# Seven small loads packed into two, and one more wide part ahead of the keys' product in each round

## What was changed

Two edits. The seven small loads of the prologue become two tiles, `small` (128 rows: convolution weights, convolution state, a bias column) and `rows_in8` (8 rows: scan starts, valid tokens, biases, the mLSTM maximum); the old names are now views of them. They are issued around the table after unit 0, where the seven came after unit 1. And in `ROUND` the number between `ss` and `kk` goes from 2 to 3; the total of 40 parts stays, so the stretch after the last step (`99`) has one less. In the last round the numbers are halved, rounded up: 1 becomes 2.

```diff
-SMALL = 7
+SMALL = 2
+SMALL_W = TAPS * 3 * H + 3 * H * HALO + 1
+ROWS_W = 2 * T + 2 * TU + 5
...
-ROUND = ["ss", 2, "kk", "trk", 2, "p1", 1, "q1", 2, "p2", 1, "q2", 3, "p3", 1, "q3", "trv", "m_trk", "m_sc", 2,
+ROUND = ["ss", 3, "kk", "trk", 2, "p1", 1, "q1", 2, "p2", 1, "q2", 3, "p3", 1, "q3", "trv", "m_trk", "m_sc", 2,
          "p4", 1, "q4", 3, "p5", 1, "q5", "m_trv", 2, "p6", 1, "q6", "m_num", 2,
          "w0", 1, "s1", 1, "x1", 2, "w1", 1, "s2", 1, "x2", 2, "w2", 1, "o", 1, "st", 1, "m_st", 2, "ms", "m_tro", 99]
...
-        convw = sb("convw", [P, TAPS * 3 * H])
-        conv_in = sb("conv_in", [P, 3, H, HALO])
+        small = sb("small", [P, SMALL_W])
+        convw = small[:, 0:TAPS * 3 * H]
+        conv_in = small[:, TAPS * 3 * H:SMALL_W - 1].rearrange("p (c h t) -> p c h t", c=3, h=H)
+        bias_q = small[0:GATE_ROWS, SMALL_W - 1:SMALL_W]
...
-        row_c = sb("row_c", [H, 2, T], F32, j_ctx)
-        valid = sb("valid", [H, 2, TU], F32, j_ctx)
+        rows_in8 = sb("rows_in8", [H, ROWS_W], F32, j_ctx)
+        row_c = rows_in8[:, 0:2 * T].rearrange("h (n t) -> h n t", n=2)
+        valid = rows_in8[:, 2 * T:2 * T + 2 * TU].rearrange("h (n t) -> h n t", n=2)
+        bias8, mp = rows_in8[:, ROWS_W - 5:ROWS_W - 1], rows_in8[:, ROWS_W - 1:ROWS_W]
...
                 if u == 0:
+                    sp.dma_start(rows_in8[:, :], A["rows8"]).then_inc(small_in, 16)
                     sp.dma_start(cst[:, :], A["table"]).then_inc(const_in, 16)
-                if u == 1:
-                    for dst, name in ((convw, "convw"), (conv_in, "conv_in"), (row_c, "scan"),
-                                      (valid, "valid"), (bias8, "bias8"), (bias_q, "bias_q"), (mp, "m_in")):
-                        src = A[name]
-                        sp.dma_start(dst[tuple(slice(None) for _ in src.shape)], src).then_inc(small_in, 16)
+                    sp.dma_start(small[:, :], A["small"]).then_inc(small_in, 16)
```

More of the change, by code:

```diff
@@ L360, in build_layer @@
         ctx.enter_context(nc.sbuf_tensor("m_room", [P, 10400], F32))
-        bias8 = sb("bias8", [H, 4])
-        bias_q = sb("bias_q", [GATE_ROWS, 1])
-        mp = sb("mp", [H, 1])
         m8 = sb("m8", [H, 1])
@@ L1532, in lay_out @@
     shared = {
-        "table": table, "joins": joins, "scan": scan,
+        "table": table, "joins": joins,
         "w_in": units.reshape(8 * H, P, 2048), "w_gates": by_tiles(w_gates),
@@ L1539, in lay_out @@
                                                    "mlstm_norm", "gdn_norm")], 1),
-        "convw": g("gdn_conv_w")[0].reshape(-1, P).T,
-        "bias_q": np.concatenate([np.pad(g(n)[0], (0, QUAD - H)) for n in ("mlstm_b_i", "mlstm_b_f", "gdn_dt_bias")] + [np.zeros(H, np.float32)])[:, None],
-        "bias8": np.stack([g(n)[0] for n in ("mlstm_b_i", "mlstm_b_f", "gdn_dt_bias", "gdn_A_log")], 1),
-    }
+    }
+    convw = g("gdn_conv_w")[0].reshape(-1, P).T
+    bias_q = np.concatenate([np.pad(g(n)[0], (0, QUAD - H)) for n in ("mlstm_b_i", "mlstm_b_f", "gdn_dt_bias")] + [np.zeros(QUAD, np.float32)])
+    bias8 = np.stack([g(n)[0] for n in ("mlstm_b_i", "mlstm_b_f", "gdn_dt_bias", "gdn_A_log")], 1)
     shared = {k: np.ascontiguousarray(v) for k, v in shared.items()}
@@ L1554, in lay_out @@
                                  g("state_gdn_S")[0, core].transpose(1, 0, 2)], 2)
-        own = {"x_t": x_t, "x_own": x_t[:, :, TU - OWN:], "states": states, "valid": valid_rows(core),
-               "m_in": g("state_mlstm_m")[0, core][:, None],
-               "conv_in": g("state_gdn_conv")[0, core].reshape(HALO, 3, H, P).transpose(3, 1, 2, 0)}
+        own = {"x_t": x_t, "x_own": x_t[:, :, TU - OWN:], "states": states,
+               "rows8": np.concatenate([scan.reshape(H, -1), valid_rows(core).reshape(H, -1), bias8, g("state_mlstm_m")[0, core][:, None]], 1),
+               "small": np.concatenate([convw, g("state_gdn_conv")[0, core].reshape(HALO, 3, H, P).transpose(3, 1, 2, 0).reshape(P, -1), bias_q[:, None]], 1)}
         maps.append(shared | {k: np.ascontiguousarray(v) for k, v in own.items()})
```

## The computation

```python
D_MODEL, SEQ, N_META, HEAD_DIM, D_FF = 2048, 256, 16, 128, 5632
MLSTM_HEADS = GDN_HEADS = 8; DEC_BATCH, DEC_SEQ, CONV_W, CHUNK = 8, 4, 4, 64

def mixer(u, st, w_in, ...):
    proj = jnp.einsum('btd,dc->btc', u, w_in)
    mq, mk, mv, mo, mi, mf, gq, gk, gv, gz, ga, gb = _split_cols(proj, IN_SIZES)
    ...                                   # mLSTM heads, from mq, mk, mv, gates mi and mf
    qkv, buf1 = causal_conv(jnp.concatenate([gq, gk, gv], axis=-1), buf0, conv_w)   # then silu
    qg = l2norm(heads(cq)) * (HEAD_DIM ** -0.5)
    kg = l2norm(heads(ck))
    lg = -jnp.exp(A_log) * jax.nn.softplus(ga + dt_bias)
    beta = jax.nn.sigmoid(gb)
    S1, og = chunked_scan(gdn_chunk, S0, (qg, kg, heads(cv), lg, beta), lead, chunk)
    ...
    return jnp.einsum('btc,cd->btd', mix, w_out), new_states

def gdn_chunk(S, inp):
    kk = jnp.einsum('bthd,bjhd->btjh', k, k)
    A = jnp.where(strict, beta * kk * decay, 0.0)
    rhs = beta[..., None] * (v - eG[..., None] * jnp.einsum('bthd,bhde->bthe', k, S))
    Wv = lax.linalg.triangular_solve(A + I, rhs, lower=True, unit_diagonal=True)
    o = eG[..., None] * (q @ S) + (qk * decay) @ Wv
    S_new = jnp.exp(GL) * S + (jnp.exp(GL - G) * k).T @ Wv

def decoder_layer(x, st, ...):
    mo, new_st = mixer(rmsnorm(x, norm_pre_mix), ...)
    x = x + rmsnorm(mo, norm_post_mix)
    g, up = _split_cols(rmsnorm(x, norm_pre_ffn) @ w_gate_up, (D_FF, D_FF))
    return x + rmsnorm((jax.nn.silu(g) * up) @ w_down, norm_post_ffn), new_st
```

## Baseline

| what | value |
| --- | --- |
| median of the runs | 853.92 us |
| the profiled execution: its time, its span | 858.03 us, 856.2 us |
| busy share of the span: PE, DVE, ACT, POOL | 84%, 33%, 26%, 5% |
| granted clock of the profiled core | 0.99 |
| chain that ended last, share: PE, DMA, ACT, DVE | 46%, 42%, 5%, 3% |
| start of the same 20 matmuls in two successive rounds, on the chain | 125.93 and 175.74 us |
| TensorE's matmuls waiting for VectorE's kn, 60 to 420 us | 5.3 us in 8 waits, longest 0.8 |
| TensorE's weight loads waiting for ScalarE's wv, 60 to 420 us | 2.4 us in 7 waits, longest 0.3 |
| the one of these at 101.22 us | 0.34 us |
| SyncE's issue of the seven small loads | 5.23 to 9.73 us |
| DMA engines, 0 to 60 us | 303 GB/s on average, of 3670 packets 946 under 512 B |

### One profiled run, no edit

How to read it: one execution, slowest core, us unless ns; L and a number is a source line. 1 busy time by engine, 2 the same in 40 slices (tenths; PEclk the granted TensorE clock), 3 DMA queues, 4 the chain that set the end, 5 groups by cost and what they waited for, 6 DMA issues and landing times.

```text
span 856.2 us, 11392 instructions; the slowest of 8 cores (850.8 to 856.2 us)
## 1 busy us (share of the span) xinstructions
PE 716.2 (84%) x4472; PEld 430.4 (50%) x4472; DVE 284.0 (33%) x723; ACT 222.3 (26%) x570; POOL 42.0 (5%) x113
## 2 busy tenths in 40 slices
PE   5799999999999999999998998665666666666676
PEld 4596978879697887969544332111111111111123
DVE  6665564746556474655413100000000000000002
ACT  6443534625353462534311010000000000000001
POOL 1020100101010010101000000000000000000000
PEclk9999999999999999999998999999999999999998
DMA  8999856563745656374799999999999999999993
GB/s 264 336 309 341 269 159 231 141 234 115 229 148 159 230 145 224 116 241 145 222 332 334 339 343 332 345 344 345 326 345 345 345 320 348 344 348 322 345 345 121
DMA packets 34522, 231.85 MB, mean 271 GB/s; under 512 B 4653, under 2 KB 5045, under 8 KB 7333
## 3 DMA queue, kind: packets, MB, share of 16 engines
q1 hardware_dynamic: 33013, 227.43, 77.7%
q0 software_dynamic: 1312, 3.65, 3.4%
q10 hardware_dynamic: 144, 0.04, 0.0%
HBM read 228.62 MB, written 2.49 MB: 270 GB/s over the span
## 4 chain that ended last, share of the span: by engine, by line
PE 46%; DMA 42%; ACT 5%; DVE 3%; issue 2%; SPq 1%; ACTq 0%
PE psum L837 27%; DMA raw<-in_w_gate_up 19%; DMA raw<-in_w_down 16%; PE psum L841 7%; PE psum L843 6%; PE psum L842 6%; DMA raw_states<-in_w_down 4%; DMA raw<-in_w_in 3%; ACT sg L615 2%; ACT whi L437 2%; SPq L508 1%; DVE dec L1181 1%; DVE kn L1181 1%; SPq L515 0%; DVE wlo L443 0%
## 5 line engine op out<-in xcount | busy, mean ns | idle before, releaser
L837 PE MATMUL psum<-raw,u 128*36 128x512 f32 x656 | 155.2, 603 | 70.6 <-DMA raw<-in_w_gate_up 67.4
L841 PE MATMUL psum<-u_hl,whi 128*128 128x276 f32 x512 | 162.0, 316 | 4.7 <-DVE wlo L443 4.7
L843 PE MATMUL psum<-u_hl,wlo 128*128 128x276 f32 x512 | 148.9, 291 | 0.0
L842 PE MATMUL psum<-u_hl,whi 128*128 128x276 f32 x512 | 148.4, 290 | 0.0
L837 PEld LDWEIGHTS psum<-raw,u 128*36 128x36 f32 x656 | 34.4, 113 | 187.9 <-DMA raw<-in_w_gate_up 120.8
L841 PEld LDWEIGHTS psum<-u_hl,whi 128*128 128x128 f32 x512 | 97.4, 190 | 13.9 <-issue 7.8
L842 PEld LDWEIGHTS psum<-u_hl,whi 128*128 128x128 f32 x512 | 97.4, 190 | 0.0
L843 PEld LDWEIGHTS psum<-u_hl,wlo 128*128 128x128 f32 x512 | 96.9, 189 | 0.0
L837 PE MATMUL psum<-raw,fh 128*36 128x512 f32 x304 | 72.3, 599 | 28.9 <-DMA raw<-in_w_down 28.8
L1181 DVE TENSOR_SCALAR gu_rows<-psum,r_ffn 36x512 f32<-36x512 f32 x11 | 8.3, 757 | 247.5 <-PE psum L837 247.5
L443 DVE TENSOR_TENSOR wlo<-raw,whi 128x1024 fp32r<-128x1024 f32 x64 | 80.7, 1266 | 9.7 <-ACT whi L437 9.7
(11 more groups left out here) (252 smaller groups left out, 750.8 us busy)
## 6 DMA issues: line engine op xcount, KB each, us to landing
raw<-in_w_gate_up SPq DMA_DIRECT2D x82, 1024.0 KB, 33.2
raw<-in_w_in SPq DMA_DIRECT2D x64, 1024.0 KB, 7.8
raw<-in_w_down SPq DMA_DIRECT2D x37, 1024.0 KB, 33.5
raw<-in_w_out SPq DMA_DIRECT2D x16, 1024.0 KB, 6.6
raw_states<-in_w_down SPq DMA_DIRECT2D x6, 1024.0 KB, 33.3
raw_states<-in_w_gate_up SPq DMA_DIRECT2D x6, 1024.0 KB, 33.5
x_t<-in_x_t SPq DMA_DIRECT2D x4, 552.0 KB, 8.5
bcast<-gate_rows POOLq DMA_DIRECT2D x7, 202.5 KB, 6.5
```

What stands on the lines that cost most here:

```text
L837: return pe.matmul(out, a, b, start=start, stop=stop, skip_group_check=True)
L841: pe.matmul(out, w_high, u_hl[:, k, 0, :], start=start, stop=False)
L842: pe.matmul(out, w_high, u_hl[:, k, 1, :], start=False, stop=False)
L843: return pe.matmul(out, w_low, u_hl[:, k, 0, :], start=False, stop=stop)
```

## Forecast, written ahead of the run

It took TensorE's in-order list and its waits for ScalarE and VectorE to bound seven of eight rounds, then the weight stream. 853.9 + 8.6 (rounds) - 0.5 (prologue) = 862.0 us, with 857.0 to 866.0 holding it 8 times in 10.

## On the chip

Run time went up by 0.6%.

| kernel | median of all runs | median of the undisturbed runs (range) | ratio to before, 95% interval |
| --- | --- | --- | --- |
| before | 854.25 us | 854.25 us (853.48 to 855.00) | |
| after | 860.01 us | 859.43 us (859.34 to 860.59) | 1.006 (1.0047 to 1.0074) |

The change costs 5.2 us. The profiled execution of before took 858.03 us, four above its median, because one core came late out of the prologue; so the two pages are compared by the length of a round and not by their spans.

What follows compares the result with a forecast made beforehand.

Steps and rivals of the forecast that it cites:

- Same work from the last mLSTM product to the keys' product: Between rounds: seven parts in both kernels, TensorE still waits for VectorE's kn until 166.01, so filling 0.68 us gains nothing.
- The wait for the copy: Chunk copy in each of seven rounds: behind two fillings of 2.5 us, TensorE waits 1.5 to 1.6 us, net 1.2.
- An earlier sum of squares gains nothing: Ahead of the keys' product: the third part only moves across the sum of squares, and VectorE's kn is still late.
- A longer round moves the end one for one: After the rounds: the weight stream binds and starts when slots come free, so a longer round delays the end equally.
- The prologue: Start of the kernel, waiting 24.1 us for a weight unit: five fewer small transfers give back about 0.5 us.
- the order: ScalarE's two fillings ahead of the chunk copy: net 1.2 us a round, 8.6 us in seven rounds.

## Afterwards

### Why the prediction was right, and where it missed

**The main cause.** The time went from 854.25 to 859.43 us (860.01 over all four runs) because ScalarE's list is placed by counts of parts. One more part ahead of the keys' product raised the count of a later step from 25 to 26, and two fillings numbered 26 (a split of a weight unit in halves and the swish of the next head's keys) slipped ahead of a small copy, that of chunk, for which TensorE then was idle 1.20 us in each of seven rounds. With only these two fillings put behind the copy again the changed kernel took 853.29 us; with only these two moved ahead of the copy the kernel before, which took 854.62 us beside them, took 862.37 us. The prediction named this, and its direction and its range (857 to 866 us around 862.0) held; it forecast 8.1 us of loss where 5.2 were measured. Two of its terms were off: the wait was sized a little too large, and a gain of the third part was put at nothing.

**Same work from the last mLSTM product to the keys' product: right.** It had said that the part only moves across the sum of squares, seven parts in both, so that filling the 0.68 us for which TensorE idled ahead of the keys' product is no gain there. That stretch is 8.06 us before and 8.07 after. The chain in it runs over ScalarE's split and swish and VectorE's queue, which the part does not touch.

**The wait for the copy: right in kind, sized too large.** It had put the copy 1.5 to 1.6 us late for TensorE. From the first small product of the chunks (w0) to the one that reads chunk it was 1.96 us before (146.03 to 147.99) and is 3.32 after (144.75 to 148.07), so 1.36 more. The step that failed is the start of the fillings: they were set after the end of the copy ahead of them, but ScalarE starts the split 0.17 us after that copy's start (145.17 and 145.34), 0.11 before its end, and the chunk copy too starts 0.09 before the last filling ends. The Trainium skill, ScalarE: Activation LUTs, What ACT_TABLE_LOAD costs, says that activations back to back overlap by about 93 ns. The rows agree where a step doesn't read what the one ahead of it wrote (the swish starts at 146.29, against 145.34 + 1.05 = 146.39); the two steps of the swish that do read it start 0.03 us after its end (146.79 against 146.76). Taking off the 0.3 us for which the weight loads of a later small product had waited for ScalarE's next copy before, a wait that is gone after, the net is 1.04 to 1.08 us a round, not 1.2.

That TensorE could do nothing else in this time is seen in the same place: the part of six wide matmuls that stands behind the product waited with it, and its own weight loads, 0.2 us behind, waited for nothing. The Trainium skill, TensorE: Matmul & The Clock Gate, Step-by-step: what each phase is for, says that only weight loads are pulled ahead and matmuls stay in program order; the row with 1.20 us of idle time agrees.

**"An earlier sum of squares gains nothing": wrong by a small amount.** With the fillings behind the copy the third part shortens a round from 49.80 to 49.56 us, and the kernel, which then has the packed loads too, from 854.62 to 853.29 us (ratio 0.9983, 0.9972 to 0.9995). The gain isn't ahead of the keys' product, where it was ruled out; it lies between the keys' product and the first small product of the chunks, which takes 29.98 us before, 29.74 after and 29.73 with the fillings put back. TensorE has no idle time in this stretch in any of the three, so what shrinks is the time of the matmuls themselves, in which the small steps and the wide parts now alternate at other places. The prediction looked at one place for the part and left out that all the later ones move too. Which of the shifted places gives the 0.24 us was not isolated. The last projecting round (of head 6) gains more: 49.02 us before, 48.26 with the fillings put back.

**A longer round moves the end one for one: nearly, by two pairs of three.** The mean time over the cores at which the last round's keys' product starts was 410.38 us with the packing alone and 417.34 with the third part alone, 6.96 apart; the cores' spans in the same executions are 850.5 and 855.9 us on average, 5.4 apart, and the times of the two kernels 6.6 apart. With the fillings put back and left as changed it is 408.54 and 416.68, 8.14 apart; the spans are 5.8 and the times 6.1 apart. So between 0.7 and 0.95 of a delay in the rounds reached the end in these two pairs. Between the kernel before and the one with only the two fillings moved it is 7.3, and the times are 7.8 apart, the whole of it; their spans (3.6 apart) tell little, as the profiled execution of before was a long one.

**The prologue: too small to see.** It had given 0.5 us back for five fewer transfers, an estimate for which it named no row that gives the size. The packing alone measured a ratio of 0.9999 (0.9989 to 1.0009), though packets under 512 B in the first 60 us fell from 946 to 520.

Set together: the order on ScalarE +7.8 us (862.37 against 854.62), the third part with the packed loads -1.3 (853.29 against 854.62), of which the packing is about 0, in sum 6.4 (as the third part without the packing: 860.97 us), where the change measured 5.2 with an interval of 4.0 to 6.3 (854.25 times 0.0047 and 0.0074). The forecast had 8.6 for the order, nothing for the third part and -0.5 for the packing. The rounds show the same size: from the first keys' product to the last, on average over the cores of the profiled executions, it is 348.7 us before and 353.9 after, 5.2 more.

### What to carry to other kernels

When several engines place their work by one shared count, inserting an element shifts every engine's order; list which fillings change sides with which waited-for steps, before asking whether the gap that is filled was on the path. Work that nobody waits for soon belongs behind the small copy that TensorE waits for: here 2.5 us of such work in front of a 0.3 us copy cost 1.0 to 1.1 us a round. A gap with a known length is a gain only if the chain that ends it gets shorter; here the part filled it and the stretch stayed at 8.07 us.

### What the runs showed that was not expected

The stream of weights after the rounds, 144.6 to 144.8 MB a core in both kernels, was shorter in kernels that reached it later: from the last round's keys' product to the end the cores took 438.1, 438.4 and 438.5 us on average in the three kernels with the fillings ahead of the copy, and 441.9, 440.1 and 440.7 us in the kernel before, in the one with the packed loads alone and in the changed one with the fillings put back. Mean rates differ as little, 326 to 329 GB/s in before and 328 to 331 in after. The profiled execution of before was four us above its median, so its 441.9 may be high. What shortens the stream was not tried.
